# A planned eight-core trunk step: attention in two halves, SyncE's transfers sorted by planned time, and a lead per kind of step

## The edit

- A block's attention units AT1 and AT2 become two units each, one for each kv head, with two score banks instead of four and one value bank instead of two. A half's exponentials wait only for the same half of the block before, not for the whole of it.
- The planner's estimates of many steps change, most of them in HGRN2 and the norms.
- SyncE's queue is built of errands, each with a planned time of its own, and sorted by that; a state's load has an own place instead of standing behind a store. Dependencies on such transfers get a lag in the plan (6 to 22 us).
- SLACK changes for three engines, and LEAD adds a constant for each kind of unit to the rank by which an engine picks its next step.
- The tanh of HF waits for the bank of HQ of two heads before.
- No matrix product, element-wise operation or transfer's size changes.

```diff
-        three = (Unit("N1", st, [("act", 1.15), ("pool", 1.2)], blk=blk, gain=gain), Unit("NH", st, [("act", 1.05)], blk=blk, gain=gain),
+        three = (Unit("N1", st, [("act", 1.3), ("pool", 1.0)], blk=blk, gain=gain), Unit("NH", st, [("act", 1.2)], blk=blk, gain=gain),
...
-            seq.append(Unit("AT2", st, [("pe", 0.6), ("dve", 2.2)], 2, blk=b - 1, mixer=m))
+            seq += [Unit("AT2", st, [("pe", 0.28), ("dve", 1.0)], 1, blk=b - 1, q=g, mixer=m) for g in range(2)]
...
-            seq.append(Unit("AT1", st, [("pe", 0.9), ("act", 2.4), ("dve", 0.7)], 4, blk=b, mixer=m))
+            seq += [Unit("AT1", st, [("pe", 0.44), ("act", 1.25), ("dve", 1.0)], 2, blk=b, q=g, mixer=m) for g in range(2)]
...
-    gw = [Unit("GWS", st, [("pe", 0.3), ("dve", 0.3)], 1, blk=b, mixer=m) if b == SB else Unit("GV2", st, [("pe", 0.47), ("dve", 1.2), ("pool", 1.3)], 1, blk=b, mixer=m) for b in st.body]
+    gw = [Unit("GWS", st, [("pe", 0.3), ("dve", 0.3)], 1, blk=b, mixer=m) if b == SB else Unit("GV2", st, [("pe", 0.47), ("dve", 1.4), ("pool", 1.25)], 1, blk=b, mixer=m) for b in st.body]
...
-        hl = [Unit("HL", st, [("act", ex), ("dve", 0.6 + nf * 0.3)], h=2 * p + hh, p=p, mixer=m) for hh in range(2)]
-        he = [Unit("HE", st, [("act", 2 * ex + 0.2), ("dve", 0.75)], h=2 * p + hh, p=p, mixer=m) for hh in range(2)]
+        hl = [Unit("HL", st, [("act", ex + 0.25), ("dve", 1.1 + nf * 0.36)], h=2 * p + hh, p=p, mixer=m) for hh in range(2)]
+        he = [Unit("HE", st, [("act", 2 * ex + 0.35), ("dve", 1.1 if st.samples else 0.15 + 0.14 * nf)], h=2 * p + hh, p=p, mixer=m) for hh in range(2)]
...
-        h2 = [Unit("HS2", st, [("pe", 0.13 * nf), ("act", ex), ("dve", 0.2 + 0.28 * nf), ("pool", 1.6)], len(groups(qb, 4)), h=2 * p + hh, p=p, mixer=m) for hh in range(2)]
-        hy = [Unit("HY", st, [("dve", 0.2 + 0.14 * nf)], h=2 * p + hh, p=p, mixer=m) for hh in range(2)]
+        h2 = [Unit("HS2", st, [("pe", 0.13 * nf), ("act", ex), ("dve", 0.25 + 0.28 * nf), ("pool", 0.8 + 0.14 * nf)], len(groups(qb, 4)), h=2 * p + hh, p=p, mixer=m) for hh in range(2)]
+        hy = [Unit("HY", st, [("dve", 0.25 + 0.14 * nf)], h=2 * p + hh, p=p, mixer=m) for hh in range(2)]
...
-                       Unit("SSQ", st, [("pe", 2.0), ("pool", 2.6), ("dve", 1.4)], 2, h=h, p=p, q=0, mixer=m), Unit("SSQ", st, [("pe", 2.0), ("pool", 2.6), ("dve", 1.4)], 2, h=h, p=p, q=1, mixer=m),
-                       Unit("SSY", st, [("dve", 0.5), ("act", 0.3), ("pool", 0.9)], h=h, p=p, mixer=m), Unit("SSZ", st, [("dve", 0.5)], h=h, p=p, mixer=m), Unit("SSE", st, [("pe", 0.1), ("act", 0.25)], 1, h=h, p=p, mixer=m)])
+                       Unit("SSQ", st, [("pe", 2.0), ("pool", 2.2), ("dve", 1.5)], 2, h=h, p=p, q=0, mixer=m), Unit("SSQ", st, [("pe", 2.0), ("pool", 2.2), ("dve", 1.5)], 2, h=h, p=p, q=1, mixer=m),
+                       Unit("SSY", st, [("dve", 0.65), ("act", 0.5), ("pool", 1.0)], h=h, p=p, mixer=m), Unit("SSZ", st, [("dve", 1.05)], h=h, p=p, mixer=m), Unit("SSE", st, [("pe", 0.1), ("act", 0.25)], 1, h=h, p=p, mixer=m)])
...
                 n += kinds["O"][0:1]
+                u.lags[kinds["O"][0]] = 6.0 + 2.0 * (u.blk - 5)
...
-                n += kinds["GXS"]
+                n += kinds["GXS"] if u.blk == 15 else []
+                x = next(x for x in kinds["D"] if x.layer == 1 and x.ends and x.blk == min(u.blk - 12, 4))
+                n.append(x)
+                u.lags[x] = 22.0
...
-            n += kinds["TB"] + get("QK2", blk=u.blk - 1) + get("QK2", blk=u.blk) + back(u, "AT2", 1)
...
+            n += kinds["TB"] + get("QK2", blk=u.blk - 1) + get("QK2", blk=u.blk) + back(u, "AT2", 2)
...
-            n += [kinds["AT1"][u.no]] + kinds["PP2"] + back(u, "AT3", 2) + (kinds["QKT"] if st.samples else [])
+            n += [kinds["AT1"][u.no]] + kinds["PP2"] + kinds["AT3"][u.no // 2 - 2:u.no // 2 - 1] * (u.no > 3) + (kinds["QKT"] if st.samples else [])
...
-            n += (back(u, "HS1", 2) + (get("SSA", h=u.h - 2) if st.samples else [])) if u.p else []
+            n += (back(u, "HS1", 2) + back(u, "HQ", 2) + (get("SSA", h=u.h - 2) if st.samples else [])) if u.p else []
...
-            n += get("SSA", h=u.h) + get("HK", st=st, h=u.h)
+            n += get("SSA", h=u.h) + get("HK", st=st, h=u.h) + back(u, "SSQ", 4)
+            for x in back(u, "SSQ", 4):
+                u.lags[x] = 20.0
...
-SLACK = dict(pe=0.12, act=0.05, dve=0.05, pool=0.05)
+SLACK = dict(pe=0.02, act=0.3, dve=0.12, pool=0.05)
...
+LEAD = dict(AT1=-0.008, BS=0.006, D=0.02, GV2=0.042, GWS=0.094, GX=0.006, GXS=0.006, HA=-0.002, HF=0.03, HL=-0.001, HQ=-0.001, HS1=-0.011, HS3=0.012, HY=0.042, N2=0.01, NH=-0.01, O=-0.01, OS=-0.036, PP2=0.005, QK2=0.171, QKS=-0.014, QKT=-0.025, SA1=-0.065, SA2=-0.002, SN1=-0.007, SN2=-0.031, SNH=0.002, SSE=-0.012, SSP=-0.002, SSQ=-0.017, SSY=-0.008, SSZ=0.059, TB=-0.015, WS=-0.157)
...
                 first = min(start for start, _, _ in found) + SLACK[e]
-                start, u, where = min((x for x in found if x[0] <= first), key=lambda x: x[1].vt)
+                start, u, where = min((x for x in found if x[0] <= first), key=lambda x: x[1].vt + LEAD.get(x[1].k, 0.0))
...
-                x.ready = max(x.ready, end + LAT[n])
+                x.ready = max(x.ready, end + LAT[n] + x.lags.get(u, 0.0))
...
-    turns["sp"] = sorted(units + [t for t in dict.fromkeys(t for u in units for t in u.w) if t.keeper], key=lambda x: x.landing if x.k == "TILE" else x.end)
...
+def errands(kinds):
+
+    out, one = [], lambda k, **kw: next(u for u in kinds[k] if all({"blk": u.blk, "gain": u.gain, "layer": u.layer, "ends": u.ends, "h": u.h}[x] == y for x, y in kw.items()))
...
+    first = [u for u in kinds["GU"] if u.j == 0 and u.lo == u.st.sl((u.st.body if u.layer == 0 else u.st.out)[0]).start]
+    c0 = first[2].starts[0]
...
+    out.append(Errand("ROW", o0.w[1].landing, o0, 5))
+    out.append(Errand("ROW", o0.w[1].landing, o0, 6))
...
+    out.append(Errand("NEW", q.end, q))
+    out.append(Errand("VROW", max(q.end, kinds["QKT"][0].w[1].landing), kinds["QKT"][0]))
+    g = kinds["GXS"][0]
+    out.append(Errand("GVS", g.end))
+    for u in kinds["D"] + kinds["DS"]:
...
+            out.append(Errand("Y", u.end, u))
...
+    out.append(Errand("NK", one("QN", blk=LAST).end))
+    out.append(Errand("GL", one("GX", blk=LAST).end))
+    s0 = min(u.starts[0] for u in kinds["HF"] if u.st.samples)
+    for u in kinds["SSQ"]:
+        out.append(Errand("STATE", s0 if u.no < 4 else kinds["SSQ"][u.no - 4].end + 10.0, u, u.no))
+        out.append(Errand("STATED", u.end, u, u.no))
+    for u in kinds["HS1"]:
...
+    return sorted(out, key=lambda x: x.t)
...
-                    for i, (g, kb) in enumerate(((0, 0), (0, 1), (1, 0), (1, 1))):
-                        b = u.bk[i]
+                    for kb, b in enumerate(u.bk):
                         vacant(b)
-                        e.matmul(bank[b.i], lhsT=kT[:, (u.blk - 1 + kb) % 4, g * 128:(g + 1) * 128], rhs=qTs(u.blk)[:, 0:512], start=True, stop=True).then_inc(bank_full[b.i], 1)
+                        e.matmul(bank[b.i], lhsT=kT[:, (u.blk - 1 + kb) % 4, u.q * 128:(u.q + 1) * 128], rhs=qTs(u.blk)[:, 0:512], start=True, stop=True).then_inc(bank_full[b.i], 1)
...
-                    for g in range(2):
-                        b = u.bk[g]
-                        e.wait_ge(pt_done, 4 * u.no + 2 * g + 2)
-                        vacant(b)
-                        for i in range(4):
-                            for kb in range(2):
-                                r = e.matmul(bank[b.i][:, i * 65:(i + 1) * 65], lhsT=PTs(g, kb)[:, i * 128:(i + 1) * 128], rhs=V65[:, (u.blk - 1 + kb) % 4, g * 65:(g + 1) * 65], start=(kb == 0), stop=(kb == 1))
-                        r.then_inc(bank_full[b.i], 1)
+                    e.wait_ge(pt_done, 2 * u.no + 2)
+                    vacant(b)
+                    for i in range(4):
+                        for kb in range(2):
+                            r = e.matmul(o[:, i * 65:(i + 1) * 65], lhsT=PTs(u.q, kb)[:, i * 128:(i + 1) * 128], rhs=V65[:, (u.blk - 1 + kb) % 4, u.q * 65:(u.q + 1) * 65], start=(kb == 0), stop=(kb == 1))
+                    r.then_inc(bank_full[b.i], 1)
...
-                    if u.no:
-                        e.wait_ge(*filled(nth("AT2", u.no - 1).bk[1]))
-                    for i, (g, kb) in enumerate(((0, 0), (0, 1), (1, 0), (1, 1))):
-                        b = u.bk[i]
+                    if u.no > 1:
+                        e.wait_ge(*filled(nth("AT2", u.no - 2).bk[0]))
...
+                        e.wait_ge(*freed(nth("HQ", u.no - 2).bk[-1]))
...
-                if u.k == "SSQ":
+                    else:
+                        e.wait_ge(sin_out[no % 4], 16 * (no // 4))
+                    if no == 0:
+                        e.wait_ge(gl_done, 2)
+                    state_in(no)
+                elif x.k == "STATED":
+                    s = no % 4
                     e.wait_ge(*freed(u.bk[1]))
```

(140 more changed lines are left out.)

63 lines of the change are left out of this document (13 added, 50 removed).

## The program it belongs to

```python
D_MODEL, BATCH, SEQ, DEC_BATCH, D_FF = 1024, 4, 4096, 128, 2816
for l in range(DEPTH):                      # DEPTH = 2
    hp, hs = _rms(xp, norm_mix[l]), _rms(xs, norm_mix[l])
    if l % 2 == 0:
        q, k, v, zu, zv = _ab_project(hp, w_in_ab[j], q_norm[j], k_norm[j])
        a = _swa_prompt(q, k, v, rel_bias, attn_sink[j])         # window 128, 8 heads, 2 kv heads
        b, gv = _chunk_gmlp(zu, zv, gmlp_ln_g[j], gmlp_ln_b[j], gmlp_w_s[j], gmlp_b_s[j])
        xp = xp + jnp.concatenate([a, b], axis=-1) @ w_out_ab[j]
        ...                                 # the same for xs, with a cache of 128 keys
    else:
        o, s = _hgrn_mixer(hp, w_in_c[j], lb[l], c_out_norm[j], w_out_c[j], s0)
        xp = xp + o
        o, s = _hgrn_mixer(hs, w_in_c[j], lb[l], c_out_norm[j], w_out_c[j], state_hgrn[j])
        xs = xs + o
    xp = _ffn(xp, norm_ffn[l], w_gate[l], w_up[l], w_down[l])
    xs = _ffn(xs, norm_ffn[l], w_gate[l], w_up[l], w_down[l])
```

## Where the time went without the edit

| what | value |
|---|---|
| time, median of 3 runs | 1759.46 us (1758.93 to 1759.89) |
| the profiled execution's own time | 1760.67 us |
| span of the profiled core 0, the slowest | 1758.8 us |
| spans of the eight cores | 1747.2 to 1758.8 us |
| TensorE (PE) busy | 1613.2 us, 92% |
| VectorE (DVE) busy | 955.6 us, 54% |
| ScalarE (ACT) busy | 709.5 us, 40% |
| GpSimd (POOL) busy | 445.1 us, 25% |
| mean granted TensorE clock, core 0 | 0.969 |
| chain of waits: on PE, DVE, ACT, POOL, DMA | 75%, 9%, 3%, 3%, 3% |

### One profiled run, no edit

The page is one execution under the profiler, slowest core; times in us unless marked ns, Lnnn a source line. Parts: engine busy times, 40 slices in busy tenths (PEclk is TensorE's granted clock), DMA queues, the critical chain, the costliest instruction groups (busy, mean ns, idle before and its releaser), DMA issues.

```text
span 1758.8 us, 35802 instructions; the slowest of 8 cores (1747.2 to 1758.8 us)
## 1 busy us (share of the span) xinstructions
PE 1613.2 (92%) x11831; PEld 988.1 (56%) x11831; DVE 955.6 (54%) x1939; ACT 709.5 (40%) x1335; POOL 445.1 (25%) x760
## 2 busy tenths in 40 slices
PE   4689999989998999997999999988788899999998
PEld 2345445656656666564465757554455367676443
DVE  3654544655545775653444555465655547655333
ACT  4755233543345673742034513353333256443100
POOL 3432232112221222420422232222322321212110
PEclk9899999999999999998999999997999899999999
DMA  9848899968979779688596989975567355463742
GB/s 201 167 59 124 138 175 184 163 99 135 209 146 178 133 139 196 111 223 180 167 223 162 172 206 174 225 136 139 142 162 161 127 156 146 110 171 101 250 153 81
DMA packets 77999, 278.17 MB, mean 158 GB/s; under 512 B 8848, under 2 KB 10544, under 8 KB 77792
## 3 DMA queue, kind: packets, MB, share of 16 engines
q0 software_dynamic: 56544, 204.50, 61.7%
q1 hardware_dynamic: 21280, 71.39, 11.7%
HBM read 368.60 MB, written 50.36 MB: 238 GB/s over the span
## 4 chain that ended last, share of the span: by engine, by line
PE 75%; DVE 9%; issue 6%; ACT 3%; POOL 3%; DMA 3%; DVEq 0%; SPq 0%; ACTq 0%; POOLq 0%
PE bank L834 63%; PE bank L1042 5%; DVE tf L1519 2%; PE bank L868 1%; DMA wt<-wall 1%; DVE tf L1557 1%; POOL wt L1661 1%; PE bank L954 1%; DMA wsc<-wt 1%; ACT hb L1149 1%; POOL qst L1647 1%; DVE tf L1504 1%; DVE hT L1345 1%; PE bank L1049 1%; DVE sm L1511 1%
## 5 line engine op out<-in xcount | busy, mean ns | idle before, releaser
L834 PE MATMUL bank<-hT,wt 128*128 128x264 bf16 (+3 forms) x5184 | 843.3, 319 | 6.8 <-DVE ft L1350 4.3
L834 PEld LDWEIGHTS bank<-hT,wt 128*128 128x128 bf16 x5184 | 507.6, 99 | 290.3 <-issue 24.7
L834 PE MATMUL bank<-wt,af 128*128 128x512 bf16 x1452 | 331.2, 381 | 2.6 <-DVE af L1355 2.3
L1661 POOL DMA_DIRECT2D wt<-wall x272 | 150.7, 558 | 675.4 <-PE bank L834 519.2
L1154 ACT ACTIVATE ft<-bank 128x320 f32<-128x320 f32 (+3 forms) x264 | 122.6, 464 | 368.8 <-PE bank L834 367.9
L1350 DVE SCALAR_TENSOR_TENSOR ft<-ft,bank 128x320 f32<-128x320 f32 (+3 forms) x264 | 137.4, 520 | 180.1 <-ACT ft L1154 179.2
L834 PEld LDWEIGHTS bank<-wt,af 128*128 128x128 bf16 x1452 | 139.9, 98 | 162.2 <-issue 7.8
L1360 DVE SCALAR_TENSOR_TENSOR X<-bank,X 128x512 f32<-128x512 f32 x132 | 91.1, 690 | 162.7 <-PE bank L834 162.7
L1355 DVE TENSOR_TENSOR af<-ft,bank 128x320 bf16<-128x320 f32 (+3 forms) x264 | 138.4, 524 | 53.1 <-DVE ft L1350 37.0
L1661 POOL DMA_DIRECT2D wt<-wsc x124 | 68.5, 553 | 288.1 <-PE bank L834 206.8
L1042 PE MATMUL bank<-wt,hT 128*128 128x256 bf16 x1056 | 129.9, 277 | 1.8 <-DVE hT L1345 1.6
(11 more groups left out here) (223 smaller groups left out, 1531.6 us busy)
## 6 DMA issues: line engine op xcount, KB each, us to landing
wt<-wall POOLq DMA_DIRECT2D x252, 512.0 KB, 10.8
wt<-wsc POOLq DMA_DIRECT2D x112, 512.0 KB, 5.3
wsc<-wt SPq DMA_DIRECT2D x52, 512.0 KB, 9.6
X<-xin SPq DMA_DIRECT2D x18, 512.0 KB, 10.2
y<-X SPq DMA_DIRECT2D x16, 512.0 KB, 4.3
X<-sin SPq DMA_DIRECT2D x16, 512.0 KB, 7.3
sts<-X SPq DMA_DIRECT2D x16, 512.0 KB, 4.0
wt<-wall POOLq DMA_DIRECT2D x20, 384.0 KB, 10.9
```

Source lines behind the costliest of these rows:

```text
L834: i = e.matmul(out, lhsT=lhs(k), rhs=rhs(k), start=(k == 0), stop=(k == nk - 1))
L1661: e.dma_start(out=W[:, u.slot, 0:u.cols], in_=src).then_inc(w_in[u.slot], 16)
```

## Measured

The kernel now needs 3.6% less time.

The changed kernel's profiled execution took 1694.07 us; over the comparison the ratio to the kernel before is 0.9638 (95% interval 0.961 to 0.9666), which on 1759.68 us is 1696 us.

What follows compares the result with a forecast made beforehand. The prediction took TensorE to set the time, with only idle time or lower-clock time to win. Its terms, -4 - 10 - 4 + 5 = -13 us, gave 1746 us, between 1722 and 1766 us.

Steps and rivals of the forecast that it cites:

- only idle time and the lower clock can be won back, by another order of the same work: Whole kernel: TensorE's products stay the same, so only its idle time or time at a lower granted clock can be won.
- three named waits of TensorE for VectorE: Two late windows, HGRN2 heads: TensorE waits 16.8, 7.0 and 5.7 us for VectorE; a third of 29.5 us won, 10 us.
- the state loads and the clock there: Late windows: state loads with their own place and a clock that falls less often, together 4 us of 46 us idle.
- half of the wait of attention's values: Attention's value products wait 8.6 us for VectorE's bias-table multiplication; halves placed apart win about half, 4 us.
- New waits: Everywhere: a new fixed order meets real durations, costing 5 us.
- The strongest way to the other side: New order stalls TensorE in full stretches: 18 us more idle against some 10 won, about 1768 us; slower by over 0.2%: 0.23.

## Looking back

### Why the prediction was right in direction and wrong in size

The blocks of tokens are worked in four stages, A to D; the samples go with C. "At equal work" below means that products which a planner moved from one stretch to another are counted where they stood, as an estimate from their measured durations.

**Which time can be won.** The step "only idle time and the lower clock can be won back, by another order of the same work" held: with the same products, TensorE's idle time fell from 145.6 to 94.4 us and its busy time by 15 us.

**The main cause, and the term that was mis-sized.** The forecast gave 10 us to three named waits of TensorE for VectorE in the HGRN2 of stage C, a third of their 29.5 us, and 4 us to the state loads and the clock there. That stretch alone went from 243 to 199 us with the same products. The three waits fell to 7.2 us, three quarters and not a third, TensorE's idle time there by 30 of 46 us, and the products took 14 us less. The cause is the new estimates of the planner's steps: with these alone on the kernel before (and one wait that the new order needs) the stretch took 210 us at equal work, 33 of the 44 us; with all the rest of the change but the old estimates 226 us. The leads and the slack, which set how an engine picks its next step, gave 14 us there by themselves, and on top of everything else 9.

**What the estimates changed.** The old order put long VectorE steps ahead of short ones for which TensorE stood: in one place TensorE was idle 3.26 and 3.76 us, each time ahead of four transposes, while VectorE was busy. The new estimates give VectorE 4.4 us more for a head with samples; by the trace's means the old ones were 3.0 us short. Much of that was not the steps themselves: the step behind the forget gate, two instructions estimated at 0.4 us, took 0.78 us alone and 2.04 in the mean, because seven of its 16 instructions in that stretch ran beside GpSimd's multiplications of the states by their decay. In the new order only three do, and it takes 1.08 us. How the 33 us divide between the better order and fewer such meetings, and which estimates did it, stays open: norms, attention and HGRN2 steps changed together, and so did those of ScalarE and GpSimd.

**What a gap costs twice.** The same products took 197.0 us in that stretch before and 183.0 after, at a granted clock of 0.88 and 0.95. The forecast had one small term for the state loads and the clock together, 4 us; the faster products alone were 14 us.

**What was put at nothing.** The forecast counted attention of the first stage and the stretch of C only. The HGRN2 of A and the stretch from there through the HGRN2 of B also became shorter, from 161.5 to 148.6 and from 225.3 to 216.7 us, some 11 and 8 us at equal work. In A either the estimates or the leads and slack alone gave 8 to 10 us.

**Attention.** The 4 us counted for half of the wait of attention's values came true as a wait (8.6 to 4.5 us), but that is not what the halves are worth: with all the rest changed and attention whole the kernel took 1709 to 1711 us, some 14 us more, 11 of them where the attention of stage B is mixed with the feed-forward of A. The new estimates alone make that stretch 10 us longer (237.6 to 247.5 us), and the halves take it back. That the time up to the HGRN2 of A fell by just 4.6 us (304.9 to 300.3 us) is the sum of these two, so its nearness to the forecast is luck.

**New waits.** Counted at 5 us. In the changed kernel only the stretch behind the HGRN2 of C grew, from 365.9 to 373.1 us, 4 us at equal work: the size was right. With the new estimates alone three stretches grew by some 20 us at equal work, so that kernel gained only 22 us. The leads and the slack are worth 37 us when put back, and only 13 us by themselves: of the 37 some 13 lie between the HGRN2 of A and the end of that of B, 9 from there to the HGRN2 of C, and 9 in that.

**State loads and the queue.** "State loads with a place of their own" were part of a 4 us term. With the old queue in the changed kernel the time was 1696 us, the same. No engine had waited for a state's load before.

**The strongest way to the other side**, new stalls in stretches that had been full (priced at 1768 us, just above the range of the forecast), did not come: the late stretch named above grew by 7 us, half of it moved products. What stays open: the estimates and the leads alone gave 22 and 13 us, the whole change without the halves 50. The 15 us above the sum may be the two working together or the lags (the delays that the plan now adds behind some transfers), which did not run by themselves.

The Trainium skill, "Trainium Architecture — The Big Picture", section "Inside one NeuronCore", states that each engine has its own instruction stream and that they meet only through semaphores. The trace agrees: VectorE worked 8 us on end in its own order while TensorE stood for two of its results, 3.26 and 3.76 us.

### What to carry to other kernels

When the order of several engines is fixed from estimated durations, compare each estimate with the trace before anything else is tuned, and look at the spread and not only at the mean: here a step estimated at 0.4 us took 0.78 us alone and 2.04 us in the mean, because another engine's step ran beside it. Such a shortfall turns up as waits of another engine, under another line. New estimates can pay at once where the old ones were worst and cost time elsewhere (33 us won in one stretch, some 20 lost in others). Ranks and slack then want to be fitted again: the same ones gave 13 us with the old estimates and 37 on top of the new. Judge a part by putting it alone and by taking it away, and before two stretches are compared, count the products in each: 13 of the 20 us by which one stretch grew were products that had moved there. Count the clock with the idle time: here 30 us less idle time came with products that took 14 us less.

### What the runs showed of the hardware

That short gaps cost so much clock was not expected: in the samples' stage the mean granted clock was 0.88 with 46 us idle of 243, and 0.95 with 16 of 199. After gaps of 3.26 and 3.76 us eleven products of 128x512 took 4.17 us, the most of it at the lower level, 1.2 GHz, and 2.54 us at the upper, 2.4 GHz.

An fp32 step of VectorE of 128x528, whose operands lie outside TensorE's result banks, took 0.48 to 0.49 us in the kernel before, and 1.34 to 2.79 us when it ran beside GpSimd's fp32 multiplications of 128x512 (1.0 us each); one of 128x16 took 0.29 to 0.30 us, and 0.92 and 2.59 us beside them. VectorE's addition of 128x512 with an operand in a bank kept its 0.68 to 0.69 us beside them.
